# Routed expert rows: weighted at the PSUM eviction and summed in DRAM by accumulating scatters, with a per-tile first norm and another place for the gate blocks

## The diff under test

- Loop: each expert row is multiplied by its token's weight as it is copied out of PSUM, by a scale of the activation on ScalarE and a multiply instead of a copy on VectorE. The scatter writes to row `token` of a DRAM tensor `accD` (576 rows) with an add, instead of to a row of its own; `accD` is first filled with the shared expert's output. Each scatter now also waits until the scatter of the item before it has landed.
- Slot table ahead of the loop: it now also places the weights; 248 columns instead of 124 in each of the 30 matmuls, three VectorE operations instead of two for each, and five buffers instead of eight.
- After the loop: `accD` is read back tile by tile, multiplied by the modulation and added to the residual; the sums on TensorE are gone.
- First norm: the tiles of x are loaded ahead of other data, each with a semaphore of its own, and normalised tile by tile.
- Gates: the first and fourth gate blocks go to the place of the key pages, and `w_br_r` to the second ring place.

```diff
--- before.py
+++ after.py
...
@@ -247,14 +248,16 @@
...
         iota64 = iota_r[:, 0:NE]
-        low_slots = masked[0:64, 0, 0:NITER]
-        row_hot = [view(QKV0 + NTT * D + 256 * k, 128) for k in range(8)]
-        item_hot = [view(QKV0 + NTT * D + 256 * k + 128, 2 * NITER) for k in range(8)]
+        low_slots = masked.rearrange("p i e -> p (i e)")[0:64, 0:2 * NITER]
+        row_hot = [view(QKV0 + NTT * D + 384 * k, 128) for k in range(5)]
+        item_hot = [view(QKV0 + NTT * D + 384 * k + 128, 4 * NITER) for k in range(5)]
+        slot_weight = [view(keep + 120 + 2 * NITER * k, 2 * NITER) for k in range(2)]
+        slot_weight3 = [s.rearrange("p (i k) -> p i k", k=2) for s in slot_weight]
         slots = [view(keep + 120 + 2 * NITER * k, 2 * NITER).bitcast(I32) for k in range(2)]
...
         itemD = scratch("itemD", (1, 136), I32)
-        ykD = scratch("ykD", (NT * 8, D))
+        accD = scratch("accD", (NT, D))
 
...
@@ -281,8 +281,11 @@
...
 
-        slot_of = [0, 1, 2, 0] + [1, 2, 0, 1, 2, 0, 1, 2] + [0, 1, 3, 0, 1, 3, 0, 1] + [n % 3 for n in range(20, 27)] + [1]
+        slot_of = [0, 1, 2, 0] + [1, 2, 0, 1, 2, 0, 1, 2] + [0, 1, 3, 0, 1, 3, 0, 1] + [3, 0, 2, 3, 0, 1, 2] + [1]
         landed_at = [16 * sum(2 if m == 26 else 1 for m in range(n + 1) if m != 3 and slot_of[m] == slot_of[n]) for n in range(28)]
+
+        def place_of(n):
+            return gate_place if n in (20, 23) else wplace[slot_of[n]]
 
...
@@ -401,8 +402,14 @@
...
 
+            load(x_all[:, 0, :], t['x_prompt'][0, 0:128, :], x_in[0])
+            load(x_all[:, 1, :], t['x_prompt'][0, 128:256, :], x_in[1])
             load(cT[:, 0, :], t['c_prompt'].rearrange("b (p c) -> p (b c)", c=DC), c_landed)
             load(cT[:, 1:NB + 1, :], t['c_sample'].rearrange("b (p c) -> p b c", c=DC), c_landed)
+            for i in range(2, NTP):
+                load(x_all[:, i, :], t['x_prompt'][0, 128 * i:128 * i + 128, :], x_in[i])
+            load(x_all[0:NSM, NTP, :], t['x_sample'].rearrange("b t d -> (b t) d"), x_in[NTP])
+            load(sstate, t['state_shift'], x_landed)
             load(badaT, t['b_ada'][0:2 * D].rearrange("(k p c) -> p k c", k=2, c=DC), g_landed)
...
@@ -521,9 +524,9 @@
...
             sp.wait_ge(kt_tr, 16 * NB)
+            weights(20)
+            sp.wait_ge(vq_mm, 4 * NB - 3)
             load(w_brr, t['w_br_r'].rearrange("(c p) n -> p c n", p=128), br_landed)
-            sp.wait_ge(vq_mm, 4 * NB - 2)
-            weights(20)
             sp.wait_ge(vq_mm, 4 * NB)
...
@@ -582,7 +586,9 @@
...
             load_down(e, 0)
-            sp.wait_ge(sd_ps, NTT)
+            for i in range(NTT):
+                sp.wait_ge(sd_out, i + 1)
+                store(accD[128 * i:128 * i + tile_rows(i)], h2[0:tile_rows(i), i, :], mod_stored)
             load_gate_up(expert(1), 1)
@@ -603,20 +609,11 @@
...
                 sp.wait_ge(y_stored[u], (rest + 4) * 8)
-            for q, i in enumerate(yk_order):
+            for i in range(NTT):
                 r = tile_rows(i)
-                src = ykD.rearrange("(t k) d -> t k d", k=8)[128 * i:128 * i + r, 0:TOPK]
-                for half in range(2):
-                    n, landed, _ = yk_of(q, half)
-                    if q >= 3 and (half == 0 or q == NTT - 1):
-                        sp.wait_ge(sum_ps, 2 * n + 2)
-                        sp.wait_ge(x1_done, 10 + 2 * n + 2)
-                    if q == NTT - 1:
-                        load(ykb[n][0:r, :, 512 * half:512 * half + 512], src[:, :, 512 * half:512 * half + 512], landed)
-                    elif half == 0:
-                        load(ykb[n][0:r], src, landed)
-            for q, i in enumerate(yk_order):
-                sp.wait_ge(h_ready, 10 + q + 1)
+                load(h2[0:r, i, :], accD[128 * i:128 * i + r], x_in[i])
+            for i in range(NTT):
+                sp.wait_ge(h_ready, 10 + i + 1)
                 dst = o['y_prompt'][0, 128 * i:128 * i + 128] if i < NTP else o['y_sample'].rearrange("b t d -> (b t) d")
...
@@ -736,36 +733,39 @@
...
 
-            def scatter(item, u, stored):
+            def scatter(item, u, stored, before):
 
...
                     pool.wait_ge(y_stored[u], stored)
-                pool.tensor_copy(s_idx[u], slots[u][:, bass.ds(item - u + 1, 1)]).then_inc(idx_s, 1)
+                pool.tensor_copy(s_idx[u], slots[u][:, bass.ds(item - u, 1)]).then_inc(idx_s, 1)
+                if before is not None:
+                    pool.wait_ge(y_stored[1 - u], before)
                 pool.wait_ge(idx_s, item + 1)
...
                 if u == 0:
-                    pool.indirect_dma_start(ykD, bass.IndirectOffsetOnAxis(s_idx[0], 0), ye[0], None,
-                                            bounds_check=item + (NT * 8 - 1), oob_is_err=False).then_inc(y_stored[0], 16)
+                    pool.indirect_dma_start(accD, bass.IndirectOffsetOnAxis(s_idx[0], 0), ye[0], None,
+                                            bounds_check=item + (NT - 1), oob_is_err=False, compute_op=ALU.add).then_inc(y_stored[0], 16)
                 else:
-                    pool.indirect_dma_start(ykD.rearrange("t (s d) -> (t s) d", s=2), bass.IndirectOffsetOnAxis(s_idx[1], 0), ye[1][:, 0:512], None,
-                                            bounds_check=item + (2 * NT * 8 - 1), oob_is_err=False).then_inc(y_stored[1], 16)
+                    pool.indirect_dma_start(accD.rearrange("t (s d) -> (t s) d", s=2), bass.IndirectOffsetOnAxis(s_idx[1], 0), ye[1][:, 0:512], None,
+                                            bounds_check=item + (2 * NT - 1), oob_is_err=False, compute_op=ALU.add).then_inc(y_stored[1], 16)
 
...
             gather(4, 0)
-            scatter(0, 0, None)
+            pool.wait_ge(mod_stored, 16 * 8 + 2 * 16 * NTT)
+            scatter(0, 0, None, None)
             gather(5, 1)
-            scatter(1, 1, None)
+            scatter(1, 1, None, 16)
             with pool.Fori(2, rest + 2, 2) as i:
                 gather(i + 4, 0)
-                scatter(i, 0, i * 8)
+                scatter(i, 0, i * 8, i * 8)
                 gather(i + 5, 1)
-                scatter(i + 1, 1, i * 8)
-            scatter(rest + 2, 0, (rest + 2) * 8)
-            scatter(rest + 3, 1, (rest + 2) * 8)
+                scatter(i + 1, 1, i * 8, i * 8 + 16)
+            scatter(rest + 2, 0, (rest + 2) * 8, (rest + 2) * 8)
+            scatter(rest + 3, 1, (rest + 2) * 8, (rest + 4) * 8)
 
@@ -789,13 +789,22 @@
...
 
-            act.wait_ge(x_landed, 16 * 6)
+            def first_square(i):
+                r = tile_rows(i)
+                act.wait_ge(x_in[i], 16)
+                done(act.activation(sqjunk[0:r], x_all[0:r, i, :], ACT.Square, accum_out=ss[0:r, i:i + 1]), sq1)
+
+            def first_root(i):
+                r = tile_rows(i)
+                act.wait_ge(ms1, i + 1)
+                act.activation(rstd[0:r, i:i + 1], rstd[0:r, i:i + 1], ACT.Sqrt).then_inc(sqrt1, 1)
+
             act.wait_ge(pool_const, 1)
             for i in range(NTT):
-                r = tile_rows(i)
-                done(act.activation(sqjunk[0:r], x_all[0:r, i, :], ACT.Square, accum_out=ss[0:r, i:i + 1]), sq1)
-            act.wait_ge(ms1, 1)
-            act.activation(rstd, rstd, ACT.Sqrt).then_inc(sqrt1, 1)
+                first_square(i)
+                if i >= 1:
+                    first_root(i - 1)
+            first_root(NTT - 1)
 
...
@@ -1138,7 +1147,7 @@
...
                 n = 128 if u == 0 else 64
-                act.activation(ye[u][0:n, 0:512], psum[0:n, 5, :], ACT.Copy).then_inc(y_a, 1)
+                act.activation(ye[u][0:n, 0:512], psum[0:n, 5, :], ACT.Copy, scale=slot_weight[u][0:n, bass.ds(item - u + 1, 1)]).then_inc(y_a, 1)
 
...
@@ -1740,30 +1740,30 @@
...
             for j in range(NTT * TOPK):
-                if j >= 8:
-                    dve.wait_ge(slot_set, j - 7)
+                if j >= 5:
+                    dve.wait_ge(slot_set, j - 4)
                 if j == 26:
                     shared_product(3)
-                dve.tensor_scalar(row_hot[j % 8], iota_r, row_of[:, j:j + 1], payload[:, j:j + 1], ALU.is_equal, ALU.mult)
-                dve.tensor_scalar(item_hot[j % 8], iota_r[:, 0:2 * NITER], item_of[:, j:j + 1], None, ALU.is_equal).then_inc(slots_in, 1)
+                dve.tensor_scalar(row_hot[j % 5], iota_r, row_of[:, j:j + 1], None, ALU.is_equal)
+                dve.tensor_scalar(item_hot[j % 5][:, 0:2 * NITER], iota_r[:, 0:2 * NITER], item_of[:, j:j + 1], payload[:, j:j + 1], ALU.is_equal, ALU.mult)
+                dve.tensor_scalar(item_hot[j % 5][:, 2 * NITER:], iota_r[:, 0:2 * NITER], item_of[:, j:j + 1], wsel[:, j // TOPK, j % TOPK:j % TOPK + 1],
+                                  ALU.is_equal, ALU.mult).then_inc(slots_in, 1)
 
             dve.wait_ge(slot_set, NTT * TOPK)
-            dve.tensor_copy(low_slots, psum[0:64, 7, 384 + NITER:384 + 2 * NITER]).then_inc(slots_in, 1)
```

(152 more changed lines are left out.)

## The computation

```python
def modulate(x, g, shift, scale):
    return rmsnorm(x, g) * (1 + scale[:, None]) + shift[:, None]

def moe_ffn(h, p):
    ...
    wsel = wsel / jnp.sum(wsel, axis=-1, keepdims=True) * ROUTED_SCALE
    gate = jnp.sum(jax.nn.one_hot(eidx, N_EXPERTS, dtype=F32) * wsel[..., None], axis=1)
    hg = jnp.einsum('td,edf->tef', h, p['w_exp_gate'])
    hu = jnp.einsum('td,edf->tef', h, p['w_exp_up'])
    act = jax.nn.silu(hg) * hu * gate[..., None].astype(hg.dtype)
    routed = jnp.einsum('tef,efd->td', act, p['w_exp_down'])
    shared = (jax.nn.silu(h @ p['w_sh_gate']) * (h @ p['w_sh_up'])) @ p['w_sh_down']
    return routed + shared

def decoder_layer(x, c, shift_prev, wkv0, attend, p):
    ...
    h = modulate(x, p['norm1_g'], sh1, sc1)
    ...
    merged = (jax.nn.sigmoid(P[..., OFF_GR:OFF_GF]) * (y_r.astype(x.dtype) @ p['w_br_r'])
              + jax.nn.sigmoid(P[..., OFF_GF:IN_COLS]) * (y_f @ p['w_br_f']))
    x = x + g1[:, None] * (merged @ p['w_out'])
    h2 = modulate(x, p['norm2_g'], sh2, sc2)
    x = x + g2[:, None] * lax.map(lambda t: moe_ffn(t, p), h2)
    y = rmsnorm(x, p['normf_g'])
```

## Where the time went without the edit

| | before |
|---|---|
| time, median of 3 runs | 1947.01 us (1945.83 to 1949.39) |
| profiled execution | 1949.88 us |
| its span | 1948.2 us |
| granted TensorE clock, mean | 0.945 |
| PE busy | 1764.8 us (91%) |
| DVE, ACT, POOL busy | 608.5, 409.4, 330.6 us |
| chain that ended last | PE 72%, DMA 12%, DVE 8%, issue 4% |

### Its profile

How to read it: one execution, slowest core, us unless ns; L and a number is a source line. 1 busy time by engine, 2 the same in 40 slices (tenths; PEclk the granted TensorE clock), 3 DMA queues, 4 the chain that set the end, 5 groups by cost and what they waited for, 6 DMA issues and landing times.

```text
span 1948.2 us, 33083 instructions
## 1 busy us (share of the span) xinstructions
PE 1764.8 (91%) x12237; PEld 1194.6 (61%) x12237; DVE 608.5 (31%) x1288; ACT 409.4 (21%) x958; POOL 330.6 (17%) x545
## 2 busy tenths in 40 slices
PE   4999988799987999996999998989999999999966
PEld 3777642588863655554777746666666666666632
DVE  1331027434334464442000036811111111111147
ACT  2010025112114333433000012111111111111121
POOL 4000000335201003331000000012222222222210
PEclk9999988889958999997999999999999999999988
DMA  8212137000105159998210052179999999999976
GB/s 281 95 44 98 44 125 258 22 3 3 24 4 194 61 153 319 325 332 291 86 61 27 2 172 71 66 280 387 392 377 382 380 383 392 385 379 383 382 246 242
DMA packets 127043, 396.96 MB, mean 204 GB/s; under 512 B 31320, under 2 KB 33370, under 8 KB 105302
## 3 DMA queue, kind: packets, MB, share of 16 engines
q1 hardware_dynamic: 101654, 333.00, 45.5%
q0 software_dynamic: 25280, 62.46, 9.1%
HBM read 381.64 MB, written 36.54 MB: 215 GB/s over the span
## 4 chain that ended last, share of the span: by engine, by line
PE 72%; DMA 12%; DVE 8%; issue 4%; ACT 3%; SPq 1%; POOL 0%; ACTq 0%; DVEq 0%; POOLq 0%
PE psum L2569 12%; PE psum L2404 10%; PE psum L1933 9%; DMA arena<-in_w_exp_up 9%; PE psum L2574 3%; PE psum L2599 3%; PE psum L2293 3%; PE psum L2414 2%; PE psum L2347 2%; PE psum L2309 2%; PE psum L2605 2%; PE psum L2311 2%; PE psum L2076 1%; PE psum L2063 1%; PE psum L2258 1%
## 5 line engine op out<-in xcount | busy, mean ns | idle before, releaser
L2569 PE MATMUL psum<-arena 128*128 128x256 f32 x1024 | 232.6, 384 | 7.2 <-DMA arena<-in_w_exp_up 6.0
L2569 PEld LDWEIGHTS psum<-arena 128*128 128x128 f32 x1024 | 192.9, 191 | 59.1 <-issue 30.5
L2404 PE MATMUL psum<-arena 128*128 128x288 f32 x768 | 191.5, 412 | 15.1 <-DMA arena<-in_w_in 10.9
L1933 PE MATMUL psum<-arena 128*128 128x292 f32 (+1 forms) x736 | 184.3, 412 | 2.0 <-DVE arena L1261 2.0
L2404 PEld LDWEIGHTS psum<-arena 128*128 128x128 f32 x768 | 147.9, 193 | 58.5 <-issue 15.7
L1933 PEld LDWEIGHTS psum<-arena 128*128 128x128 f32 (+1 forms) x736 | 137.3, 187 | 48.5 <-issue 7.3
L686 POOL TENSOR_TENSOR arena<-arena 64x256 f32<-64x256 f32 x102 | 75.2, 738 | 423.7 <-DVE arena L1375 385.5
L1783 DVE TENSOR_TENSOR arena<-arena,psum 128x256 f32<-128x256 f32 x64 | 22.8, 357 | 335.3 <-ACT arena L1127 335.3
L2574 PE MATMUL psum<-arena 128*64 128x256 f32 x1024 | 117.8, 379 | 2.3 <-issue 1.1
L2599 PE MATMUL psum<-arena 128*128 128x512 f32 x256 | 115.2, 592 | 0.0
L2574 PEld LDWEIGHTS psum<-arena 128*64 128x64 f32 x1024 | 83.8, 134 | 47.0 <-issue 25.2
(11 more groups left out here) (498 smaller groups left out, 2585.3 us busy)
## 6 DMA issues: line engine op xcount, KB each, us to landing
arena<-in_w_exp_gate SPq DMA_DIRECT2D x64, 1024.0 KB, 8.0
arena<-in_w_exp_up SPq DMA_DIRECT2D x64, 1024.0 KB, 11.3
arena<-in_w_exp_down SPq DMA_DIRECT2D x64, 1024.0 KB, 12.1
arena<-in_cache_v POOLq DMA_DIRECT2D x128, 256.0 KB, 5.4
arena<-in_cache_k SPq DMA_DIRECT2D x128, 256.0 KB, 5.3
arena<-in_w_ada SPq DMA_DIRECT2D x12, 2048.0 KB, 11.1
arena<-in_w_in SPq DMA_DIRECT2D x10, 2048.0 KB, 8.5
arena<-ykD SPq DMA_DIRECT2D x3, 3072.0 KB, 17.2
```

The lines of the kernel that those rows point to most:

```text
L1933: ins = pe.matmul(psum[0:M, banks[k], 0:NCOL // 2], w[:, c, :], hT[:, c, NCOL // 2 * k:NCOL // 2 * (k + 1)], start=(c == 0), stop=(c == DC ...
L2404: ins = pe.matmul(psum[:, b0 + half, 0:NT // 2], w[:, a, col], src[:, a, NT // 2 * half:NT // 2 * (half + 1)], start=(a == 0), stop=(a == ...
L2569: ins = pe.matmul(psum[:, 2, EFF * k:EFF * k + EFF], hgT[0][:, c, :], wgu[0][:, k, c, :], start=(c == 0), stop=(c == DC - 1))
```

## Expected

The expert loop was taken as the bound, with PE and the DMA engines (94%) both nearly full. Tail -32, start -9, gates -3, slot table +7, fill +2, adding scatters +27 sum to -8: 1939 us, range 1908 to 1980.

## Measured

The edit cost 0.99% of the run time.

| | before | after |
|---|---|---|
| time, median of 4 runs | 1948.20 us (1945.83 to 1950.55) | 1967.42 us (1961.55 to 1973.64) |
| ratio to before, 95% interval | | 1.0099 [1.0065, 1.0133] |
| profiled execution, span | 1949.88, 1948.2 us | 1967.39, 1965.7 us |
| granted TensorE clock, mean | 0.945 | 0.934 |
| first weight products of the modulation | 34.70 | 24.81 |

The change made the kernel 1% slower. By the two spans: everything ahead of the expert loop ends 15.0 us earlier, the loop (first expert product to the issue of the last scatter) grows from 604.1 to 670.7 us, 66.5 more, and what follows it is 34.0 shorter. -15.0 + 66.5 - 34.0 = 17.5, the difference of the spans (PE is the matmul side of TensorE, PEld its weight loads).

What follows compares the result with a forecast made beforehand.

Steps and rivals of the forecast that it cites:

- The tail: Behind the last scatter: 68 us for reading six rows a token and summing them become about 36, so 32 us less.
- The start: First norm: squares by tile start some 9 us earlier, and the first weight products, at 34.70, move by as much.
- The gate blocks: Ahead of the gate products: the wait for gate blocks near 909 us loses about 3 us.
- The slot table: Ahead of the loop: 30 wider steps, 124 more columns and one VectorE operation each, add about 7 us.
- The filling of the sum tensor: Ahead of the loop: filling the sum tensor delays the second expert's weights by about 2 us.
- The expert loop: Loop: adding scatters also read their destination; doubled cost on a full DMA gives about 34 us, taken as 27.
- The add itself: Loop: adding doubles a scatter's DMA cost, 6% of 573 us, about 34; part may fit in gaps, so 27.
- The order: Loop: scatters now run one after another; named only as the strongest way to slower, with no term in the sum.
- the rival: Loop: if adding makes landing 10.5 us against 9.3 an item, items follow scatters, about 1990 us; slower overall got 0.36.

## Review

### Why the prediction was wrong

It forecast 8 us less (1939 us, range 1908 to 1980) and the kernel took 1967.42 us, 19 us more than before, inside the range and on the other side. The terms, one by one:

- **The tail, right.** It forecast 32 us less behind the last scatter: 68.1 us became 34.1, so 34 less. What stands there now is the last scatter up to its landing (3.8), the reload up to its first tile (3.7), five tiles at about 4.4 us of VectorE each with the last root (23.4), and the last store (3.3).
- **The start, right.** Squaring tiles as they land, ahead of the weights, was to bring the first weight products 9 us forward. They went from 34.70 to 24.81 us.
- **The gate blocks, under-sized.** 3 us were forecast. PE's wait ahead of the first gate product fell from 10.9 to 7.8 us, as forecast, but a second wait of 4.2 us, for the next blocks in the middle of that stage, went as well. In all PE reached the output projection 22.1 us earlier where 12 had been forecast for the start and the gates; some 5 of the 22 are in neither, and no run splits them.
- **The slot table, right.** 7 us more were forecast for the wider steps: VectorE took 14.9 us for the 30 before and 22.0 after. So the loop began 15.0 us earlier.
- **The filling of the sum tensor, over-sized.** 2 us were forecast for weights that it delays. With the tensor filled but plain scatters into it the loop took 603.3 us beside 604.1 before, so nothing of it shows.
- **The expert loop, the step that failed.** The prediction doubled the engine time of a scatter for the add, 34 us on a full DMA, and then let 7 of them fit into gaps: 27. For the order of the scatters its sum had nothing. The loop grew by 66.5 us. Two things were wrong in it.
  - The add itself. With plain scatters in the same order (a kernel that leaves out the sum), the loop was back at 603.3 us and the kernel at 1898.30 us, ratio to before 0.974 [0.9705, 0.9776]. With the adds kept but each going to one of two sum tensors, so that none waits for its neighbour, the loop took 657.2 us, 53 more than with plain scatters laid out the same way. By estimate from the queue shares an add took about 2.2 times the engine time of a plain scatter (1.31 us against 0.59), some 46 us in all, and the weights beside the adds cost the engines some 9 us more. Nothing of it fitted into gaps: DMA was 94% busy before and is 93% busy after, while the rate fell from 373 to 336 GB/s. That this is engine time and not latency was shown by loading only half of each down matrix, with the adds and two sums kept (one run): the loop fell from 657.2 to 586.8 us, with PE busy 572 of them, though an add took as long to issue and nearly as long to land.
  - The order. The prediction named it only as the rival and charged it nothing in the sum. Adds issued strictly one after another cost 13 us more (670.7 against 657.2; up to 20 by the medians of the two kernels); plain scatters in the same order cost nothing (603.3 against 604.2). An add landed a median 9.5 us after its issue, and the next scatter followed 0.9 us behind a landing, where scatters had been issued every 9.25 us before; so they came every 10.3 us and set the pace. GpSimd waits for them with a gather behind it in its program, PE waits up to 5.1 us at a time for that gather (33.8 us in 550), and the granted clock falls to 0.96 over the loop, so that the same 3040 matmuls take 597 us and not 583. With two sums and the full weights the clock stayed at 1.00 and PE took 585 us.

The rival, items that follow scatters landing one after another, did come about in the loop: it gave an item 10.5 us in place of 9.3, and the scatters of the changed kernel came 10.3 apart in place of 9.25. At 1990 us it was too dear by 10 us in the loop (64 times 1.2 is 77, and the loop grew by 66.5) and by some 14 elsewhere, where the change gained 49 us and not the 35 that the sum had. But it isn't the whole cause: with the order gone and the adds kept, the full DMA engines held the scatters 10.1 us apart, so the two limits lie close together, and taking away the order alone gives back only 13 to 20 us.

The Trainium skill, DMA: Bandwidth & Descriptors, section Rules for kernel authors, says that an accumulating transfer reads its destination and writes it later, and that another write landing in between is lost, so one has to wait for the earlier transfer's semaphore. That is why a kernel with a single sum can't drop the order. No run here shows what happens without it; the run without the order used two tensors.

The main cause of the measured outcome: adding in the scatter made each scatter about twice as dear on DMA engines that the expert weights already filled, 53 of the 66.5 us by the profiled executions, and the order that adding to one tensor demands made up the rest. What the change gained elsewhere, 49 us, was less. Left open is why an add takes 2.2 times the engine time and not 2.0; the bytes of the software queue are 0.45 MB an item in both, its packets 257 an item and not 225, and no run splits it further. Open too is how far a loop of plain scatters would fall with half of the down matrices.

### What to carry to other kernels

Adding in a scatter doesn't remove the work of the sum, it moves it to the DMA engines. Price it by their busy share where the scatter runs: in this loop, at 94% busy, all of it came on top of the time, and a 34 us shorter tail doesn't pay for it. Adds to one tensor also need an order, so compare the landing time of one with the time of an item, and look at what else stands behind that wait in the same engine's program. The per-tile first norm and the new place of the gate blocks are worth keeping: PE reached the output projection 22.1 us earlier with them. A kernel with these alone was not run.

### What the runs showed of the hardware

- An adding scatter took GpSimd 1.58 us to issue and a plain one 1.05, by the means of the loop (even and odd items alike). The last one of the kernel, behind the loop's weights, landed in 3.7 us, where the last one took 2.7 in the kernel before and 2.4 in the changed kernel with plain scatters.
- In the changed kernel the small index copy of GpSimd right behind an adding scatter took 0.72 to 0.74 us, where the one behind a plain scatter or ahead of it took about 0.2.
- Single waits of PE of up to 5.1 us went with a lower granted clock (0.96 over the loop), while waits of up to 1.7 us ahead of nearly every item, 54 us in 550, left it at 1.00.
